# Rotary sum and gated retention product of the mixer slots on GpSimd in place of VectorE

## What was changed

In every slot the sum `rot = m1 + m2` (128x1024, float32 in, bfloat16 out) and the product `ret = gn * sg` (128x512, float32 in, bfloat16 out) are issued by GpSimd and no longer by VectorE. In GpSimd's list the product stands right behind `catl`, ahead of the accumulating DMA and the shift; the sum stands right behind the shift. The sum has one more wait, for the state matmuls that read the `rot` buffer two tiles earlier.

```diff
@@ def dve_rope(e, B, S, F, T):
     e.tensor_tensor(m2[:, :, 1, :], v[:, :, 0, :], sin, ALU.mult).then_inc(S["free01"], 1)
-    e.wait_ge(S["free01"], F.up("01", "qk", T))
-    e.tensor_tensor(B["rot%d" % (T % 2)][:], B["m1"][:], B["m2"][:], ALU.add).then_inc(S["rot"], 1)
@@ def dve_slot(e, B, S, F, tau, c):
     if tau >= 6:
         dve_x1(e, B, S, F, tau - 6, 1)
-    if tau >= 2:
-        dve_ret(e, B, S, F, tau - 2)
     dve_scale(e, B, S, F, tau + 4)
@@ def pool_slot(e, G, B, S, F, tau, c):
     if tau >= 2:
         pool_cat(e, B, S, F, tau - 2)
+        pool_ret(e, B, S, F, tau - 2)
     if tau >= 6:
         pool_acc_x1(e, G, B, S, F, tau - 6)
     pool_shift(e, B, S, F, tau + 4)
+    if tau != 1:
+        pool_rot(e, B, S, F, tau)
...
     if tau >= 1:
         pool_rs(e, B, S, F, tau - 1, c)
     pool_xcb(e, B, S, F, tau, c)
+    if tau == 0:
+        pool_rot(e, B, S, F, 1)
...
+def pool_ret(e, B, S, F, t):
+    e.wait_ge(S["free4"], F.up("4", "o", t))
+    e.wait_ge(S["free1"], F.up("1", "vg", t))
+    if t >= 2:
+        e.wait_ge(S["full6"], F.up("6", "retT", t - 2))
+    e.tensor_tensor(B["ret%d" % (t % 2)][:], B["gn"][:], B["sg%d" % (t % 2)][:], ALU.mult).then_inc(S["ret"], 1)
+
+def pool_rot(e, B, S, F, T):
+    e.wait_ge(S["free01"], F.up("01", "qk", T))
+    if T >= 2:
+        e.wait_ge(S["full7"], F.up("7", "kv", T - 2))
+    e.tensor_tensor(B["rot%d" % (T % 2)][:], B["m1"][:], B["m2"][:], ALU.add).then_inc(S["rot"], 1)
```

More of the change, by code:

```diff
@@ L1219, in dve_program @@
     dve_x1(e, B, S, F, 10, 1)
-    dve_ret(e, B, S, F, NT - 2)
     dve_bn(e, B, S, F, NT - 1, c)
@@ L1359, in dve_x1_last @@
                         ).then_inc(S["free" + bank], 1)
[L1362 to L1367, removed]
 BG_EARLY = (5, 6, 7, 10)
@@ L1562, in dve_ffn @@
                 dve_scale(e, B, S, F, NT + 4 * s + 4 + SCALE_AT[s].index(m))
-            if s == 0 and m == 0:
-                dve_ret(e, B, S, F, NT - 1)
             dve_ffn_bg(e, B, S, F, s, m, c)
@@ L1773, in pool_tail @@
     pool_cat(e, B, S, F, NT - 2)
+    pool_ret(e, B, S, F, NT - 2)
     e.wait_ge(S["full1"], F.up("1", "vg", NT - 1))
@@ L1780, in pool_tail @@
     pool_cat(e, B, S, F, NT - 1)
+    pool_ret(e, B, S, F, NT - 1)
     pool_acc_x1(e, G, B, S, F, 11)
```

## The program it belongs to

```python
def rotary(t, pos):                       # ends in a sum of products
    t1, t2 = t[..., : d // 2], t[..., d // 2:]
    return jnp.concatenate([t1 * cos - t2 * sin, t1 * sin + t2 * cos], axis=-1)

proj = h @ w_in
q, k, v, g_ret, x_lru, g_lru = jnp.split(proj, offs, axis=-1)
qh = rotary(heads(q), pos)
kh = rotary(heads(k), pos) * (RET_HEAD_DIM ** -0.5)
o, s_ret_new = retention(qh, kh, vh, s_ret)
mu = jnp.mean(o, axis=-1, keepdims=True)
var = jnp.mean((o - mu) ** 2, axis=-1, keepdims=True)
o = ((o - mu) * lax.rsqrt(var + EPS))
ret_out = jax.nn.silu(g_ret) * o          # the gated retention product
mix = jnp.concatenate([ret_out, lru_out], axis=-1) @ w_out
x = x + gate_m * mix
```

## The kernel as it stood

| | us |
|---|---|
| Time, median of 3 runs | 984.29 |
| lowest and highest | 981.65, 984.32 |
| profiled execution, span of the slowest core (core 6) | 983.2 |
| spans of the 8 cores | 970.9 to 983.2 |

### Profiler output for the unedited kernel

One profiled execution on the slowest core, in us unless ns is written; L12 is line 12 of the kernel. 1 busy time (PEld: TensorE's weight loads), 2 busy tenths in 40 slices (PEclk: granted clock), 3 DMA queues, 4 the chain that ended last, 5 costly groups with the idle time before them and its releaser, 6 DMA issues.

```text
span 983.2 us, 16129 instructions; the slowest of 8 cores (970.9 to 983.2 us)
## 1 busy us (share of the span) xinstructions
PE 861.2 (88%) x5165; PEld 431.3 (44%) x5244; DVE 566.5 (58%) x1001; ACT 428.5 (44%) x719; POOL 284.8 (29%) x400
## 2 busy tenths in 40 slices
PE   0464887799888798899999999999999999999996
PEld 0431543345444444444444465544444444444442
DVE  0164575677889587867454442477535774266643
ACT  3133665677777375655133321344423433243310
POOL 4121543445547255553115013111141102300000
PEclk9997877799999999878888879999999999999998
DMA  8999844436363466679999943410043101431002
GB/s 208 172 182 181 156 113 70 86 92 146 90 131 90 126 172 171 173 145 164 182 236 195 169 88 74 121 36 9 23 110 86 44 1 37 114 91 39 1 23 86
DMA packets 51906, 108.94 MB, mean 111 GB/s; under 512 B 10336, under 2 KB 20208, under 8 KB 50544
## 3 DMA queue, kind: packets, MB, share of 16 engines
q0 software_dynamic: 19920, 53.22, 33.8%
q1 hardware_dynamic: 31904, 54.68, 17.2%
HBM read 124.60 MB, written 21.82 MB: 149 GB/s over the span
## 4 chain that ended last, share of the span: by engine, by line
PE 75%; DVE 10%; DMA 6%; issue 5%; POOL 1%; ACT 1%; DVEq 0%; SPq 0%; POOLq 0%; ACTq 0%; another core or an unknown queue 0%
PE ps L834 16%; PE ps L830 16%; PE ps L862 16%; PE ps L584 9%; PE ps L700 5%; DMA sb_wada<-w_ada 3%; PE ps L596 2%; PE ps L776 2%; DMA sb_tab<-c_rope 1%; PE ps L562 1%; DVE sb_m L1274 1%; PE ps L737 1%; PE ps L576 1%; DMA sb_s_S<-st_ret 1%; DMA sb_xe<-xp 1%
## 5 line engine op out<-in xcount | busy, mean ns | idle before, releaser
L834 PE MATMUL ps<-sb_hT,sb_wg 128*128 128x512 bf16 x691 | 173.1, 393 | 0.8
L830 PE MATMUL ps<-sb_hT,sb_wc 128*128 128x512 bf16 x687 | 172.3, 393 | 1.1
L1547 DVE SCALAR_TENSOR_TENSOR sb_ac<-ps,sb_vfm,sb_ac 128x511 f32<-128x511 f32 (+1 forms) x176 | 131.8, 749 | 60.5 <-ACT sb_ac L1124 44.0
L584 PE MATMUL ps<-sb_win,sb_hT 128*128 128x512 bf16 x496 | 132.3, 426 | 9.0 <-DVE sb_m L1276 6.7
L834 PEld LDWEIGHTS ps<-sb_hT,sb_wg 128*128 128x128 bf16 x704 | 70.7, 100 | 89.1 <-issue 25.8
L830 PEld LDWEIGHTS ps<-sb_hT,sb_wc 128*128 128x128 bf16 x704 | 70.4, 101 | 87.2 <-issue 24.4
L1123 ACT ACTIVATE sb_ucar<-ps 128x2 f32<-128x2 f32 x88 | 15.2, 172 | 207.1 <-PE ps L830 207.1
L862 PE MATMUL ps<-sb_wdn_hi,sb_aT 128*128 128x512 bf16 x439 | 103.6, 386 | 0.6 <-issue 0.2
L584 PEld LDWEIGHTS ps<-sb_win,sb_hT 128*128 128x128 bf16 x512 | 53.3, 107 | 81.9 <-issue 43.6
L1746 POOL TENSOR_TENSOR sb_h<-sb_xt,sb_sh_row 128x1024 bf16<-128x1024 f32 x28 | 69.0, 2464 | 55.2 <-DVE sb_xt L1244 43.1
L1583 DVE TENSOR_TENSOR sb_yt<-ps,sb_gate_f 128x512 f32<-128x512 f32 x32 | 21.7, 690 | 108.5 <-PE ps L862 63.3
(11 more groups left out here) (252 smaller groups left out, 1291.1 us busy)
## 6 DMA issues: line engine op xcount, KB each, us to landing
sb_wada<-w_ada POOLq DMA_DIRECT2D x12, 1024.0 KB, 12.1
sb_tab<-c_rope SPq DMA_DIRECT2D x16, 512.0 KB, 6.4
sb_xt<-x_scr SPq DMA_DIRECT2D x16, 512.0 KB, 3.6
yp<-sb_yt SPq DMA_DIRECT2D x15, 512.0 KB, 4.5
sb_xt<-xp SPq DMA_DIRECT2D x12, 512.0 KB, 5.7
sb_win<-w_in POOLq DMA_DIRECT2D x6, 1024.0 KB, 46.5
sb_x1t<-xp POOLq DMA_DIRECT2D x12, 512.0 KB, 5.9
x_scr<-sb_x1t SPq DMA_DIRECT2D x12, 512.0 KB, 6.9
```

Source lines behind the costliest of these rows:

```text
L584: i = e.matmul(ps, hT[:, kc, cols(T % 4)], B["win%d" % j][:, kc, :], start=kc == 0, stop=kc == 7)
L830: i = e.matmul(B["ps" + bu][:, :], wc[:, c, kc, :], B["hT0"][:, kc, :], start=kc == 0, stop=kc == 7)
L834: i = e.matmul(B["ps" + bg][:, :], wg[:, c, kc, :], B["hT0"][:, kc, :], start=kc == 0, stop=kc == 7)
L1547: i = e.scalar_tensor_tensor(ac[:, sh:512], B["ps" + bu][:, 0:512 - sh], B["vfm"][:, o:o + 1], ac[:, sh:512], ALU.mult, ALU.add)
```

## Expected

TensorE was taken to set the pace for most of each mixer slot, VectorE only in some. Losses of 8 us and 10 us made 18 us, less 5 us relief: plus 13 us, so 997 us, range 987 to 1006.

## Timing with the edit

| | before | changed |
|---|---|---|
| first comparison, median of 4 | 984.31 us | 1005.12 us |
| lowest and highest | 981.65, 999.55 | 1001.62, 1008.20 |
| profiled execution, span of the slowest core | 983.2 us (core 6) | 1000.0 us (core 4) |

A forecast was written before the change was run, and what follows sets the result against it.

The forecast's parts named there:

- The rival, GpSimd holding up VectorE: Follow-ups' rival: GpSimd delays VectorE's statistics and small operations, setting the pace; 10 us or more at equal clock; no chance given.
- The ordinary slot loses 0.8 us, eleven of them 8 us: Ordinary mixer slots: GpSimd's 2.36 us sum starts TensorE's transposes about 0.8 us later; about 8 us over some eleven slots.
- In slots that VectorE leads, the product taken from it gives 0.67 us back: Mixer slots led by VectorE: moving the product returns about 0.67 us, leaving a loss of 0.3 to 0.6 us.
- Four slots behind the sample masks lose 2.5 us each, as TensorE already waits for the shift in them: Slots with GpSimd late from masks: product before shift, slower sum behind; about 2.5 us each, 10 us in all.
- VectorE's relief brings 5 us back: VectorE, relieved of 1.9 us a slot, does convolution, scan and statistics earlier, cutting TensorE's waits; 5 us off, an estimate.
- The sum, plus 13 us: Whole kernel: 18 us of losses in ordinary and mask slots, less 5 us for VectorE's relief, gives plus 13 us.

## Looking back

### Why the prediction was right, and what it mis-sized

The prediction was 997 us, range 987 to 1006, slower with a chance of 0.90; measured were 1005.1 us, which is slower and inside the range near its end.

Two terms are used here. A slot runs from the start of TensorE's transposes of q and k of one tile to that of the next, and "slots 5 to 12" are the seven from the transposes of tile 5 to those of tile 12. "At equal clock" means: on a second chip, over all cores of all kept executions, a straight line through a core's span against its mean granted TensorE clock, read at 0.94. These differences hold to some 3 us.

**Main cause: the sum that ends the rotary step is made in 2.35 us by GpSimd where VectorE took 1.23 us, and TensorE waits for it.** In the kernel before TensorE waited 1.8 us in all for this sum, in the changed kernel 13.0 us (each on the slowest core). With both operations on GpSimd as in the change, but TensorE's transposes of q and k put behind the v projection, the loss against the kernel before with the same order was 3.3 us at equal clock, and not 13.6 us. With the sum alone on GpSimd the kernel was 8.1 us slower at equal clock and slots 5 to 12 lost 8.4 us, with the product alone 4.7 and 1.8 us, with both 13.6 and 10.9 us.

**The rival, GpSimd holding up VectorE, is real and the smaller part.** VectorE's `vpe`, a small operation on 128x4 elements behind the statistics, went from 0.17 to 1.19 us. The Trainium skill, "SBUF — State Buffer", section "Who interferes with whom", says that a VectorE operation with two SBUF inputs or in a two-port mode, and a GpSimd operation that reads SBUF, shut each other out of a shared port pair for the whole instruction. The trace agrees: `vpe` ends with GpSimd's sum, while the statistics that VectorE reads from PSUM keep their 0.88 us. `vpe` has one input from SBUF, so by that rule it ran in a two-port mode, which no run here shows. But with sum and product left on VectorE and the sum only repeated by GpSimd, so that `vpe` took 1.13 us, the slots led by TensorE kept their 20.4, 20.4 and 18.7 us, and slots 5 to 12 lost 2.0 us in all, against 10.9 us with the change. With TensorE's transposes put late `vpe` was still held up for 1.20 us, and the loss was 3.3 us. The 4.7 us of the product alone hold both its hold-up of VectorE and its place ahead of the shift, and no run parts the two.

**Step by step.**

- *The ordinary slot loses 0.8 us, eleven of them 8 us.* The direction and the reading of the slack (0.4 us between the end of the sum and the transposes) held. At full clock the three slots led by TensorE lost 1.1, 1.0 and 1.1 us and the next two 1.1 and 1.4 us, a third more than the 0.8 us and over. From the end of the sine product to the transposes it takes 2.80 us and not 1.75: the two hand-overs, to GpSimd and from it, took 0.21 and 0.24 us, where 0.15 us was put in for one. The count was too high: the first five slots took 114.1 to 120.4 us in all in the changed kernel and 116.4 to 125.7 us before, and no loss shows in them.
- *In slots that VectorE leads, the product taken from it gives 0.67 us back.* This step failed. In the slot in which VectorE works for the samples, with the product alone moved, an operation of 0.41 us was held up for 3.31 us instead of 2.08 us, by `catl` and the product one behind the other, and the slot grew by 1.1 us.
- *Four slots behind the sample masks lose 2.5 us each, as TensorE already waits for the shift in them.* The waits of the kernel before were misread: of the 8.1 us in four waits that the prediction took for these slots, 5.2 us lie in the first slot of all and 0.6 us ahead of the first masks; behind masks TensorE waited twice, 1.9 and 0.5 us. The queue on GpSimd (product, shift, sum) is as foreseen, the sizes are not: the four slots that end with the transposes of tiles 11, 12, 13 and 14 grew by 1.2, 4.0, about 1.3 and about 1.5 us. In the longest of them 1.7 us are not a wait: behind two idle stretches of 1.84 and 1.70 us the granted clock was 0.57 and 16 matmuls took 5.30 us and not 3.61. On core 2 of the same execution, which had waits of 1.83 and 1.69 us and kept the clock, this slot grew by 2.3 us. The prediction priced waits by their length alone. The longest of the four waits, on core 6 of the kernel before:

```profile
98.50 1.01 PE L576 MATMUL ps<-sb_identb,sb_h 128*128 128x128 bf16 x8 [5.19 <-POOL sb_h L1746]
```

- *VectorE's relief brings 5 us back.* No run shows these 5 us. VectorE's busy time fell by 15 us, but on core 0 between 185 and 440 us its wait for the scores (L659) rose from 13.3 to 25.1 us and that for q and k from 12.9 to 18.6 us. The time that it won there became idle time, as TensorE was later.
- *The sum, plus 13 us.* At equal granted clock the change costs 13.6 us on the second chip. That this meets the forecast is in part luck: five ordinary slots (5.7 us) and four behind the masks (8.0 us) lost about 14 us and not 18, and the 5 us taken off are not seen. The measured 21 us is that of the slowest core. In the changed kernel's four executions this core had a mean clock of 0.923, 0.926, 0.906 and 0.905, in the profiled execution of the kernel before 0.926, and 0.01 of clock goes with 4 to 5 us. The change did not lower the clock (0.932 against 0.930 over all cores, without three executions above 1080 us), so the 7 us between 14 and 21 go with which cores drew a low clock, of which the prediction says nothing; for the first chip that is argued, as only one execution of the kernel before has its clocks there. On the second chip the medians stand 11 us apart, without the same three.

What stays open: why the first five slots lose nothing though TensorE waits for the sum in them too; whether the change makes executions above 1080 us likelier (3 of 8 on the second chip, none of 17 of the kernel before); and which cores get the low clock. With the product alone the slot between the transposes of tiles 11 and 12 took from 33.2 us at a clock of 0.95 to 37.1 us at 0.82, in one execution.

### What to carry to other kernels

Ask of an operation that is to move to a slower engine how long after its end its reader comes: here the slack was 0.4 us, the operation became 1.1 us longer and got a hand-over at each end, and the relief of an engine with idle time bought nothing that shows. Where such a move is wanted all the same, give the reading engine other work first; 1.7 us of independent matmuls ahead of the transposes hid the slower sum. With eight cores compare cores at equal granted clock before the slowest one.

### What the hardware showed that was not expected

- Operations with two float32 inputs from SBUF and bfloat16 output: the sum of 128x1024 takes 1.225 us on VectorE and 2.35 us on GpSimd (1.92 times), the product of 128x512 0.68 us and 1.27 us. The Trainium skill, "GPSIMD Engine Reference", section "3.1 Elementwise — side-by-side cycle accounting", has 1.96 times for a wider addition in float32; the trace agrees.
- The hold-up of a VectorE operation adds up over operations of GpSimd that stand one behind the other: 0.41 us became 2.08 us beside one and 3.31 us beside two.
- A lower clock need not cost time: in the slot between the transposes of tiles 8 and 9 of the kernel before the same 16 matmuls took 3.61 us on three cores and 5.30 us on five, and the slot was 23.8 us on all of them.
- The lower clock comes to some cores of a die and not to others. Between 200 and 240 us of the changed kernel's first profile cores 0 and 1 had 1.00 and cores 2 and 3, of the same die, 0.81 (core 1, then core 2):

```profile
200.00:240.00 40.00, 36.23 (x273) 18.78 (x272) 26.86 (x54) 28.11 (x39) 27.21 (x32) 1.00 0.51 109
...
200.00:240.00 40.00, 37.53 (x246) 18.52 (x248) 23.77 (x48) 23.86 (x33) 22.74 (x23) 0.81 0.48 104
```

The Trainium skill, "TensorE: Matmul & The Clock Gate", section "Seeing it yourself", tells of a limiter that takes a whole die to 13/16 of the clock. The 0.81 agrees with that figure; that the whole die has it does not hold in this execution.
